# Swapped queries issued from GpSimd's queue, and a new order of three groups of steps

**Profiler page.** How to read it: one execution, slowest core, us unless ns; L and a number is a source line. 1 busy time by engine, 2 the same in 40 slices (tenths; PEclk the granted TensorE clock), 3 DMA queues, 4 the chain that set the end, 5 groups by cost and what they waited for, 6 DMA issues and landing times.

```text
span 1185.0 us, 22407 instructions
## 1 busy us (share of the span) xinstructions
PE 1142.2 (96%) x8682; PEld 1087.9 (92%) x8682; DVE 716.2 (60%) x1418; ACT 454.0 (38%) x1237; POOL 2.6 (0%) x5
## 2 busy tenths in 40 slices
PE   7989999999999999999999999999999999999998
PEld 6989999999989988899998999999999999888998
DVE  6646666566457477754583755656654946866433
ACT  7324334343344344521242343443434434453113
POOL 0000000000000000000000000000000000000000
PEclk9989999999999999999999999999999999999999
DMA  6711120211122021141322102112021312205203
GB/s 201 246 54 33 41 64 24 54 32 46 41 63 53 21 60 50 54 164 36 144 72 67 54 24 59 33 44 61 24 59 38 71 32 51 60 1 180 71 3 142
DMA packets 123576, 77.83 MB, mean 66 GB/s; under 512 B 42304, under 2 KB 116032, under 8 KB 123472
## 3 DMA queue, kind: packets, MB, share of 16 engines
q1 hardware_dynamic: 122608, 75.08, 21.9%
q10 hardware_dynamic: 864, 1.32, 0.4%
HBM read 49.82 MB, written 12.71 MB: 53 GB/s over the span
## 4 chain that ended last, share of the span: by engine, by line
PE 85%; DVE 7%; ACT 3%; issue 3%; DMA 1%; SPq 1%; DVEq 0%; ACTq 0%
PE psum L886 40%; PE psum L874 20%; PE psum L951 5%; PE psum L968 5%; PE psum L939 3%; PE psum L942 3%; PE psum L1000 2%; PE psum L1065 1%; DVE mix L1410 1%; PE psum L1037 1%; PE psum L1012 1%; PE psum L1030 1%; DVE UL L1420 1%; DVE WL L1463 1%; ACT P_late L1297 1%
## 5 line engine op out<-in xcount | busy, mean ns | idle before, releaser
L886 PE MATMUL psum<-UH,WH 128*128 128x384 f32 (+2 forms) x1632 | 530.0, 325 | 7.0 <-DVE UL L1420 4.1
L886 PE MATMUL psum<-UL,WH 128*128 128x384 f32 (+2 forms) x1632 | 524.4, 321 | 0.0
L874 PE MATMUL psum<-UH,WL 128*128 128x384 f32 (+2 forms) x1632 | 518.7, 321 | 1.3 <-DVE WL L1463 1.3
L886 PEld LDWEIGHTS psum<-UH,WH 128*128 128x128 f32 x1632 | 308.2, 189 | 10.8 <-DVE UL L1420 5.5
L874 PEld LDWEIGHTS psum<-UH,WL 128*128 128x128 f32 x1632 | 308.4, 189 | 1.9 <-DVE WL L1463 1.9
L886 PEld LDWEIGHTS psum<-UL,WH 128*128 128x128 f32 x1632 | 308.6, 189 | 0.3
L1283 ACT ACTIVATE PT<-psum 128x512 f32<-128x512 f32 (+5 forms) x260 | 112.6, 487 | 68.3 <-PE psum L951 67.3
L1544 DVE TENSOR_TENSOR_SCAN X<-X,stick 16x16 f32<-16x16 f32 (+5 forms) x144 | 100.8, 739 | 48.9 <-ACT X L1274 48.9
L1274 ACT ACTIVATE X<-psum 128x264 f32<-128x264 f32 (+9 forms) x240 | 92.1, 443 | 18.1 <-DVE rest_T L1562 11.0
L951 PE MATMUL psum<-ident,X 128*128 128x128 f32 x576 | 82.8, 279 | 11.1 <-ACT Vn L1237 7.4
L1547 DVE TENSOR_TENSOR_SCAN X<-X 128x352 f32<-128x352 f32 (+4 forms) x96 | 85.8, 941 | 12.8 <-ACT X L1274 12.6
(11 more groups left out here) (181 smaller groups left out, 1149.3 us busy)
## 6 DMA issues: line engine op xcount, KB each, us to landing
w_raw<-in_w_in SPq DMA_DIRECT2D x36, 512.0 KB, 4.1
h_spill<-X SPq DMA_DIRECT2D x16, 520.0 KB, 6.2
X<-h_spill SPq DMA_DIRECT2D x16, 520.0 KB, 5.4
w_raw<-in_w_in SPq DMA_DIRECT2D x32, 256.0 KB, 3.7
q_swap<-qk_even SPq DMA_DIRECT2D x64, 64.0 KB, 2.1
q_swap<-qk_odd SPq DMA_DIRECT2D x64, 64.0 KB, 2.1
w_raw<-in_w_out SPq DMA_DIRECT2D x16, 256.0 KB, 2.9
w_raw<-in_w_out SPq DMA_DIRECT2D x32, 128.0 KB, 3.2
```

The source lines that it names most:

```text
L874: return pe.matmul(out_columns, WL[:, j % 2, k, :], UH[:, k, uses], start=False, stop=(k == KT - 1))
L886: pe.matmul(out_columns, WH[:, j % 2, k, :], u[:, k, uses], start=(k == 0 and u is UH), stop=False)
```

**Old kernel.**

| | before |
|---|---|
| time, median of 3 (lowest to highest) | 1185.5 us (1184.78 to 1186.62) |
| the profiled execution: its time / its span | 1186.79 us / 1185.0 us |
| granted TensorE clock, mean | 0.994 |
| PE busy | 1142.2 us (96%) |
| DVE busy | 716.2 us (60%) |
| ACT busy | 454.0 us (38%) |
| POOL busy, instructions | 2.6 us (0%), 5 |
| chain that ended last, PE's share | 85% |

**Computes.**

```python
def hybrid_layer(h, pos, norm_g, w_in, w_out, sinks):
    u = rmsnorm(h, norm_g)
    proj = jnp.einsum('bld,de->ble', u, w_in)
    sb_q, sb_k, sb_v, sb_g, sw_q, sw_k, sw_v, sw_g = jnp.split(proj, splits, axis=-1)
    sb_o = stick_breaking_attention(sb_q, sb_k, sb_v) * jax.nn.silu(sb_g)     # reshapes left out
    sw_o = sliding_window_gqa(rope(sw_q, pos), rope(sw_k, pos), sw_v, sinks) * jax.nn.silu(sw_g)
    mix = jnp.concatenate([sb_o, sw_o], axis=-1)
    return h + jnp.einsum('ble,ed->bld', mix, w_out)

# stick-breaking attention, one block of queries (16 meta queries, then blocks of 128):
    z = jnp.einsum('bqhd,bkhd->bhqk', qf[:, q_start:nk], kf[:, :nk])
    log_beta = jax.nn.log_sigmoid(z)
    log_1m = jnp.where(causal, log_beta - z, 0.0)
    tail = lax.cumsum(log_1m, axis=3, reverse=True) - log_1m
    a = jnp.where(causal, jnp.exp(log_beta + tail), 0.0)
    return jnp.einsum('bhqk,bkhd->bqhd', a, vf[:, :nk])
```

**Modification.** Three things. The DMAs of swapped queries are issued by GpSimd, in the same order and with the same waits, instead of by Sync; Sync's weight loads stand at the next projection step. For the first pair the projection order becomes q0, q1, k0, q2, k1, k2, with the scores of block 0 after q2 and those of block 1 after k1. And of the value transposes, `turn_v` part 1 stands ahead of q's second chunk and part 2 after its third (before: both after the second); of `turn_sv`, parts 2 and 3 stand ahead of the projection of the fifth task (before: part 2 at the end of the fourth, part 3 after the fifth).

```diff
@@ sb_unit
         q[0].append(("turn_v", p, 0))
         if p == 0:
             q[0] += [("q_swap", 0, b) for b in range(Q_RING)]
-            k[0] += stick_scores(0, 0, 0) + stick_scores(0, 1, 0) + [("R", 0, 0)]
+            q[2] += stick_scores(0, 0, 0)
+            k[1] += stick_scores(0, 1, 0) + [("R", 0, 0)]
             k[2].append(("AV_rest", 0, 0))
-        q[1] += [("turn_v", p, 1), ("turn_v", p, 2)]
+            queries_keys = [q[0], q[1], k[0], q[2], k[1], k[2]]
+        q[1].insert(0, ("turn_v", p, 1))
+        q[2].append(("turn_v", p, 2))
...
-            return [start] + q + k
+            return [start] + queries_keys
@@ swa_fill
-        tasks[3] += [("turn_sv", 0), ("turn_sv", 1), ("turn_sv", 2)]
-        tasks[4] += [("turn_sv", 3), ("turn_sv", 4)]
+        tasks[3] += [("turn_sv", 0), ("turn_sv", 1)]
+        tasks[4] = [("turn_sv", 2), ("turn_sv", 3)] + tasks[4] + [("turn_sv", 4)]
@@ sync
-                def swap_queries(p, b):
...
+                split = []
                 for step in LAYER_STEPS[l]:
+                    if step[0] == "proj":
+                        for j in split:
+                            load(j + 2)
+                            if l == 0 and j == 1:
+                                for i in range(KT):
+                                    spill(i)
+                            if j == IN_TILES + 1:
+                                reload()
+                        split = []
                     if step[0] == "split_w" and step[1] + 2 < TILES and step[2:] != ("high",):
-                        load(step[1] + 2)
...
-                    elif step[0] == "q_swap":
-                        swap_queries(*step[1:])
+                        split.append(step[1])
@@ gpsimd
+            for l in range(DEPTH):
+                def swap_queries(p, b):
+
+                    g, slot = p * BLOCKS + b, (p * BLOCKS + b) % Q_RING
+                    pool.wait_ge(q_in.sem, q_in.at(l, 3 * p + chunk_of(q_start(b) + n_queries(b) - 1) + 1))
+                    if g >= Q_RING:
+                        gone = divmod(g - Q_RING, BLOCKS)
+                        pool.wait_ge(z_full.sem, z_full.at(l, 2 * scans_until(*gone)))
+                    queries = slice(q_start(b), q_start(b) + n_queries(b))
+                    for a in (0, 64):
+                        other = 64 - a
+                        pool.dma_start(q_swap[a:a + 64, slot, :, 0:n_queries(b)].bitcast(F32),
+                                     stick_qk[p % 2][other:other + 64, 0:2, queries].bitcast(F32))\
+                            .then_inc(q_swapped[slot].sem, 16)
+
+                for step in LAYER_STEPS[l]:
+                    if step[0] == "q_swap":
+                        swap_queries(*step[1:])
```

More of the change, by code:

```diff
@@ L151, in sb_unit @@
             q[0] += [("q_swap", 0, b) for b in range(Q_RING)]
-            k[0] += stick_scores(0, 0, 0) + stick_scores(0, 1, 0) + [("R", 0, 0)]
+            q[2] += stick_scores(0, 0, 0)
+            k[1] += stick_scores(0, 1, 0) + [("R", 0, 0)]
             k[2].append(("AV_rest", 0, 0))
-        q[1] += [("turn_v", p, 1), ("turn_v", p, 2)]
+            queries_keys = [q[0], q[1], k[0], q[2], k[1], k[2]]
+        q[1].insert(0, ("turn_v", p, 1))
+        q[2].append(("turn_v", p, 2))
         if p == 0:
             if first:
-                return [start_steps(lambda kind, p: {"v": v, "g": g}[kind])] + q + k
+                return [start_steps(lambda kind, p: {"v": v, "g": g}[kind])] + queries_keys
             c1, c2 = norm_pieces(1, 0), norm_pieces(2, 0)
@@ L772, in _ @@
                     load(2)
+                split = []
                 for step in LAYER_STEPS[l]:
-                    if step[0] == "split_w" and step[1] + 2 < TILES and step[2:] != ("high",):
-                        load(step[1] + 2)
[L776 to L780, removed]
-                    elif step[0] == "q_swap":
-                        swap_queries(*step[1:])
+                    if step[0] == "proj":
[7 more added lines that the diff above has]
+                        split = []
+                    if step[0] == "split_w" and step[1] + 2 < TILES and step[2:] != ("high",):
+                        split.append(step[1])
                     elif step[0] == "proj" and step[1] < IN_TILES and ORDER[step[1]][0] in ("sk", "sq"):
```

**Effect.** The edit saved 1.7% of the run time.

| | before | after |
|---|---|---|
| time, median of 4 (lowest to highest) | 1185.14 us (1183.72 to 1186.62) | 1164.51 us (1164.21 to 1165.87) |
| ratio, 95% interval | | 0.9828 (0.9811 to 0.9845) |
| the profiled execution: time / span | 1186.79 / 1185.0 us | 1164.74 / 1162.9 us |
| granted clock, mean | 0.994 | 0.998 |
| PE busy | 1142.2 us (96%) | 1134.4 us (98%) |

The change makes the kernel 20.6 us (1.7%) faster. TensorE's idle time (span minus busy) fell from 42.8 to 28.5 us, and its busy time by 7.8 us though it runs the same 8682 matmuls: some of them ran at half clock before. (A busy time unites overlapping matmuls, so a part of the 7.8 can also lie in how they overlap.)

The account below looks back on a forecast made before the run. TensorE was taken to set the time (busy 96% of the span). Gains of 10.4 + 2.9 + 7.4 + 1.3 = 22.0 us gave 1163.5; 2.5 taken back made 1166.0 us, range 1159.0 to 1178.0.

Parts of the forecast that it names:

- two waits of 2.4 us: First pair of each layer: block 0's scores wait for DVE subtractions of k's first chunk; 4.8 us in all would go.
- 0.7 for ScalarE behind it: First pairs: the wait for ACT behind the DVE subtractions, 0.7 us, would go too.
- 4.9 from matmuls at half clock: First pairs, slow matmuls after the idle stretch: 3.2 us at clock 0.50, 1.7 in the second layer at 0.72, would go.
- six waits of 1.2 us: Value transposes: six waits for copies of turned values, 7.4 us in all, would go since the parts are spread.
- 1.3 of the 2.6 at the window values: Waits behind the window values' copies: 2.6 us listed, half of it counted as gain, 1.3.
- Forecast were 2.9: Block 4's swap, held in Sync's queue behind a weight load: with its own queue TensorE's wait goes, 2.9 us over two layers.
- The 2.5 us taken back for waits left or new: Allowance against the summed gain of 22.0 us, for waits that remain or appear: 2.5 us, giving 1166.0.
- The unpriced item, GpSimd's transfers: 128-column swaps issued by GpSimd, which had issued no transfer here; no row priced them, a swap has 5.7 us.
- a pair that took 9.5 us: Strongest opposite case: GpSimd's pair needs 9.5 us, not 3.3; 3.8 lost at block 4 in eight passes, 1194 us; slower 0.07.

**Why the prediction was right.**

The prediction put the gain of the whole change at 22.0 us, took 2.5 back for waits that might be new, and said 1166.0 us; measured were 1164.5 us against 1185.1, 20.6 us less, inside its range of 1159 to 1178. The profiled spans differ by 22.1 us.

**The main cause** is that TensorE, which sets the pace of this kernel (busy for 96% of the span), stopped waiting at three kinds of places. At two of them work that it could do was put where it had waited; these two together, with the swaps left on Sync's queue, took 19.2 us off (15.4 to 22.9). At the third, worth 2.5, a transfer now comes in time. Each was run on its own:

- Projecting k's first chunk before q's third in the first pair of each layer, with the scores of blocks 0 and 1 one projection later, took 9.4 us off (6.3 to 12.5; profiled spans 10.4). Forecast were 10.4: two waits of 2.4 us for DVE to subtract the high part of k's first chunk, 0.7 for ScalarE behind it, and 4.9 from matmuls at half clock. With q's third chunk (2.8 us, 61.21 to 64.02 in the timeline after) between k's first chunk and the scores that read it, the wait is gone. By the profiles all of this gain falls in the first pairs, 6.1 us in layer 0 and 4.6 in layer 1.
- Spreading the transposes of values, alone, took 11.3 us off (7.4 to 15.2; spans 8.7). Forecast were 8.7: six waits of 1.2 us, and 1.3 of the 2.6 at the window values.
- Issuing the swapped queries from GpSimd instead of Sync, with Sync's weight loads at the next projection step, took 2.5 us off when both orders were in place (1167.34 to 1164.84) and 3.8 (1.5 to 5.9) on its own. Forecast were 2.9.

So most of the gain comes from the order of steps, and the queue, the largest part of the diff, is the smallest part of the gain.

**The half clock was the least obvious term, and it was real.** Before, the granted clock stood at 0.50 (1.2 GHz) from 66 to about 72.5 us, right behind the idle stretch ahead of block 0's scores; after it is 1.00 from 57 to 90. A sum of waits alone would have given 5.5 us for the first pair, which is below the measured interval of 6.3 to 12.5. The two kernels that leave that idle stretch, the one with the queue alone and the one with the transposes alone, left the half clock (0.50 from 66 to 72 in both). The means of the profiled executions say the same: 0.994 before is 1185.0 x 0.006 = 7.1 us lost to the clock, 0.998 after is 1162.9 x 0.002 = 2.3 us, a difference of 4.8 beside the forecast 4.9. (The mean has three digits, so each carries 0.6 us.) That the two agree so well is partly luck, since the cost of this stretch changes from one execution to the next: the forecast took 1.7 us for layer 1 from one profile (0.93 over 640 to 665), while the two kernels with the stretch left in lost about 3.7 in the same place (0.99 and 0.87, and 0.94 and 0.95, over 600 to 640 and 640 to 665). The Trainium skill, "TensorE: Matmul & The Clock Gate", section "What's actually happening", says that the gate passes half or all clock pulses by how busy the array has lately been. The trace agrees: 0.50 stands behind the idle stretch, and 1.00 where the stretch is gone. But an idle stretch did not always bring it: 1.4 us ahead of block 4's scores left the clock at 1.00, and about 2.9 us spread over 40 us at the end of layer 1 left it at 1.00 in one trace and at 0.96 in another.

**The sizes of single terms.** The starts of block 7's value products, one a pair, are milestones that both profiles share. By them the two first pairs gave 12.5 us in one profile of the new kernel and 13.2 in the other, where the forecast had 10.4 + 2.9 = 13.3. They give 1.4 us a pair for the transposes, 8.5 in all, where the forecast had 7.4: it counted the idle time ahead of the matmuls, 1.2 us each, while the weight loads in front of them had waited up to 1.5. At the window values it had 1.3 and 0.9 came (the lead goes from 10.9 to 11.4 between the third and the fourth pair in layer 0, from 21.6 to 22.0 in layer 1): ScalarE's three copies behind `turn_sv` part 4 now hold up the next transposes by 1.1 us in each layer, before by 0.4. That these misses of up to about 1 us cancel is luck.

**The 2.5 us taken back for waits left or new** had no row behind them. In the profile after, TensorE has two waits that the one before does not list, 1.2 us near the start and 0.4 for `rest_T`. The term was too large if read by the profiled spans (22.1 gained) and about right by the medians (20.6), and the second is luck: the executions of the kernel before vary with their granted clock (1184.22 us at 0.998 to 1194.25 at 0.989 in one session), and its median moved from 1185.1 to 1186.7 and 1188.6 between the sessions, more than this term.

**The unpriced item, GpSimd's transfers,** was the way in which the time could have gone up: a pair that took 9.5 us would have cost 30. On GpSimd a transfer takes 587 ns to issue and 2.0 us to land, on Sync it took 607 and 2.1. The two are nearly the same for these 64 KB transfers. The forecast gave a pair 3.3 us on Sync, both issues and then 2.1 to land; but the landing time counts from the start of the issue, so a pair takes 0.6 + 2.1 = 2.7 there and 2.6 on GpSimd, well inside the 5.7 that the schedule leaves. The Trainium skill, "DMA: Bandwidth & Descriptors", section "Latency and other measured facts", gives about 0.6 us to the first byte for the hardware path (Sync) and about 1 us for the software path (GpSimd). No such difference shows in the medians here.

**What the queue cured** has two parts, and the forecast named one. Before, block 4's swap was issued 3.1 us after its slot came free (78.3 to 81.4), behind a weight load that waited for DVE. It then landed 3.7 and 3.5 us after its issue began, not 2.1, right behind that load; the second half began at 82.04, and with 2.1 it would have landed at 84.1, about when TensorE began to wait (84.2). By this reckoning it took both to make most of the wait of 1.4 us. With both orders in place and Sync's queue it was the same (slot free at 73.2, issued at 75.8 behind a load, landed after 3.6), and TensorE lost 1.9 us over the two layers. GpSimd issued it at 73.8, ahead of the load of 75.6, and it landed after 2.0. GpSimd's queue does not make a transfer behind a load faster: there too such a pair took 3.5 us. No run issues the swap ahead of the weight load on Sync's own queue, which might do the same.

**What to carry to other kernels.**

On an engine that is nearly always busy, list its waits by their releaser and look for independent work that the list of steps could put between the producer and the consumer: here one 2.8 us projection was enough. Look at the granted clock right behind each idle stretch, as half of what a stall costs may stand there as slow matmuls and not as waiting (3.2 us beside 2.7 of waits in layer 0). See that a small transfer which something waits for is issued as soon as it can be and not right behind a large one, be it by a queue of its own or by the order in its queue, but count what its wait costs the busy engine first: here it was worth 2.5 us of 20.6.

**What the runs showed of the hardware.**

- A transfer of 64 KB, 64 partitions to 64, costs nearly the same on GpSimd's queue as on Sync's: 587 against 607 ns to issue, 2.0 against 2.1 us from the start of the issue to the landing. The longest issue was 937 ns on GpSimd and 2009 ns on Sync.
- On either queue such a transfer took longer to land when a larger one was in flight at its issue: 3.5 against 2.0 us on Sync, 3.3 against 2.0 on GpSimd (medians). The large one was never moved with all else kept, so that it is the cause is argued, not shown.
- The same 8.53 MB of swapped queries are 20736 DMA packets on Sync's queue (122608 less 101872) and 4608 on GpSimd's, by the queues' lines in the two profiles.
- The time of the kernel before follows its granted clock from one execution to the next (1184.22 us at 0.998, 1194.25 at 0.989, 10.0 us, where 0.9% of the span is 10.7). The whole change varies less: its 10 runs lie within 1163.8 and 1166.5, with clocks of 0.997 to 1.000.
